# The end of a token mixer: attention tiles squared in the loop, one square root for two norms, two output units woven together

## The chip, the cores and the metric

The kernel runs on one core of a Trainium2 chip. Its time is the device time of one execution, in microseconds (us). Before the change the median of 3 runs is 2298.76 us (2297.86 to 2298.85).

## What is computed

Two transformer-like blocks run one after the other on 512 tokens of width 1024, in float32. The change lies in the second block's token mixer, at its end:

```python
def token_mixer(h, ...):
    z = h @ w_in                                   # u (pool), q, k, v
    pool_out = pool_mix(u, w_pool, pool_scale)     # 4 groups of 128 channels, windows 2, 4, 8, 16
    attn_out = swa_with_sinks(q, k, v, sinks)      # 8 heads of 64, window 128, 4 tiles of 128 channels
    y = concatenate([rms_norm_2(pool_out, g_pool), rms_norm_2(attn_out, g_attn)])
    return y @ w_out                               # 1024 x 1024
def rms_norm_2(x, g):
    return x * rsqrt(mean(x * x, axis=-1) + 1e-6) * g
```

Before it come the first block and a feed-forward layer (FFN), and after it a second FFN.

## The kernel before

Activations lie with channels on the 128 partitions and the 512 tokens along the free axis, so a tensor of width 1024 is 8 tiles of 128x512. Each engine has its own hand-written instruction stream; they meet in semaphores.

**Units.** A weight matrix is cut into units of 128 output channels. A unit has 24 matmuls of 512 columns: for each of 8 input tiles k the products (w_hi, a_hi), (w_hi, a_lo) and (w_lo, a_hi), since each float32 operand is split into a high and a low part (L620). ScalarE (ACT) makes w_hi from w_raw (L1165, `hi`) and VectorE (DVE) makes w_lo (L1727, `lo`). The two buffers of each part alternate, so unit n+2 can be split only when unit n has left TensorE (PE). Results alternate between the two banks of `pg`; a unit begins when the one two before it has been read. SyncE (SP) loads w_raw four units ahead.

**The attention loop.** Sixteen blocks s (4 head pairs i by 4 token blocks n) run through a pipeline of 16 + 3 steps. In step s PE does `scores(s)` (L1101), `turn(s-2)` (transposes, L1112), `values(s-3)` (L1125), and in the first 15 steps a third of one of the five units in `MFILL`, the last of which, ("mu", 0), makes the pooling input `up[:, 0]`. DVE does `bias(s)` (L2343 to L2351), `normed(s-1)` (L2357 to L2363) and every fourth step copies a finished attention tile from PSUM to `mo[:, 4+i]` (L2398, semaphore `oat`). ACT does `prob(s)` (Exp, L1650 and L1652) and `pt_copy(s-2)` (L1658). The pooling windows are summed by GpSimd (POOL, L2495), the differences `wd[:, g]` are made by DVE in `means(g)` (L2370 to L2374), PE multiplies by the pooling weights in `pooled(g)` (L645), and ACT scales the result into `mo[:, g]` (L1662) and squares it (L1182). Group 0 is the last: `means(0)` in step 16, and PE's and ACT's `pooled(0)` behind the loop.

**The end.** Norm 6 is that of the four pooled tiles, norm 7 that of the four attention tiles. ACT squares, POOL adds (L2425), PE sums over channels (`token_sums`, L651: the sum tile as weights against one column of ones, 16 instructions), ACT takes the root (L1187), DVE the reciprocal (L1739), PE spreads it over the partitions (`spread`, L658, 8 instructions), DVE copies it to `rstd` (L1743), scales the tiles (L2403), ACT makes a_hi (L1684, L1688) and DVE a_lo (L1784). Then PE runs the output units ("mo", 0) to ("mo", 7), whose results ACT squares (L1208) and stores (L1692).

Of the kernel before, what the change touches and what calls it, by code (L numbers as in the profile page):

```python
# [17 lines left out]
ALU = mybir.AluOpType  # L18
# [101 lines left out]
def build(nc, a, out):  # L120

    ctx = ExitStack()
    with ctx:
# [478 lines left out]
        def _(pe):  # L602
# [540 lines left out]
            pooled(0)  # L1143

            norm(6)
            norm_out(6)
            norm(7)
            norm_out(7)
            for t in range(KT - 2):
                unit(("mo", t), ready=None if t else fresh("out"))  # L1150
# [7 lines left out]
        def _(act):  # L1158
# [507 lines left out]

            for s in range(16 + 3):
                if s < 16:
                    prob(s)
                if 0 <= s - 2 < 16:  # L1670
                    pt_copy(s - 2)
                if s < 15 and s % 3 == 2:
                    after(MFILL[s // 3])
                for k in MAUX.get(s, []):
                    if k[0] == "yp":
                        pooled(k[1])
            pooled(0)
            root(6)
            for i in range(PT_):
                act.wait_ge(S("oat"), i + 1)  # L1680
                square(7, i, mo[:, PT_ + i])
            for t in range(PT_):
                act.wait_ge(S("mh"), t + 1)
                act.activation(a_hi[:, t], mo[:, t], ACT.Copy).then_inc(S("a_hi"), 1)  # L1684
            root(7)
            for t in range(PT_, KT):
                act.wait_ge(S("mh"), t + 1)
                act.activation(a_hi[:, t], mo[:, t], ACT.Copy).then_inc(S("a_hi"), 1)  # L1688
            for t in range(KT - 2):
                unit_out(act, ("mo", t))  # L1690
                full_square(2, t, bank(("mo", t)))
                act.activation(hb2[:, t], bank(("mo", t)), ACT.Copy, scale=v("mix_post", t)).then_inc(S("evA"), 1)  # L1692
                after(("mo", t))
# [28 lines left out]
        def _(dve):  # L1722
# [11 lines left out]
            def recip(nu, parts_=(0, 1), src=nb):  # L1734
# [9 lines left out]
                dve.wait_ge(S("rstd"), nu + 1)  # L1744
# [632 lines left out]
            MEANS = {7: 3, 10: 2, 13: 1, 16: 0}  # L2377
            for s in range(16 + 3):
# [6 lines left out]
                if s < 15 and s % 3 == 2:  # L2385
                    key = MFILL[s // 3]
                    evac(key, zq[:, 1 + key[1]] if key[0] == "mq" else up[:, key[1], PW:])
                if s % 3 == 0 and 0 < s < 16:
# [10 lines left out]
            for nu, t0, at_ in ((6, 0, 50), (7, PT_, 54)):  # L2399
                recip(nu)  # L2400
                for t in range(t0, t0 + PT_):
                    g = at_ + t - t0
                    dve.scalar_tensor_tensor(mo[:, t], mo[:, t], gate_p[:, g:g + 1], rstd[:], ALU.mult, ALU.mult)\  # L2403
                        .then_inc(S("mh"), 1)
                for t in range(t0, t0 + PT_):
                    low("out", t, mo[:, t])
# [12 lines left out]
        def _(pool):  # L2419
# [82 lines left out]
            for nu in (6, 7):  # L2502
                adds(nu)
# [75 lines left out]
```

## Time and profile before

| | |
|---|---|
| median of 3 runs | 2298.76 us |
| the profiled execution: its time, its span | 2289.16 us, 2287.3 us |
| PE busy | 2197.5 us (96%) |
| DVE busy | 1281.6 us (56%) |
| ACT busy | 826.8 us (36%) |
| POOL busy | 199.5 us (9%) |
| mean granted TensorE clock | 0.975 of full |

The span is the time from the first to the last instruction of one profiled execution; moments below are us from its start. A matmul's busy time is that of a pipelined instruction, so successive ones overlap: the distance from start to start is the rate.
### The profile page before, as it was taken

What the parts mean: (1) busy time and instruction counts of PE and PEld (TensorE: products, weight loads), DVE (VectorE), ACT (ScalarE), POOL (GpSimd) and SP (SyncE); (2) the same over time, 40 slices, a digit from 0 to 9 for tenths busy, and PEclk for the clock granted to TensorE, in tenths of its full rate; (3) what the DMA queues carried; (4) which work ended last, traced back from release to release, by engine and by line L of the source; (5) the groups of instructions that cost most, each with busy time, mean ns of one, the idle gap of its engine ahead of it and who ended that gap; (6) DMA issues with size and microseconds to landing.
All of it is one profiled execution on the core that took longest, in us unless ns stands there. A gap on an engine that the chain in (4) does not pass through costs nothing.

```text
span 2287.3 us, 34911 instructions
## 1 busy us (share of the span) xinstructions
PE 2197.5 (96%) x14254; PEld 1835.3 (80%) x14254; DVE 1281.6 (56%) x1899; ACT 826.8 (36%) x1273; POOL 199.5 (9%) x142
## 2 busy tenths in 40 slices
PE   6998999998999999999999999999999889999998
PEld 5877777787788878888888888888888579888887
DVE  4788899987555555444443454444127835444413
ACT  4345433345354233332322353232234544233222
POOL 0100222211213101000000100000000210000000
PEclk9999999999999999999999989999999989999999
DMA  4242111121011224333332323323322112333331
GB/s 157 77 138 65 44 55 43 57 73 58 29 48 57 66 92 155 92 98 95 104 105 91 116 59 93 101 92 112 101 68 69 44 50 65 101 92 101 107 102 50
DMA packets 56203, 189.88 MB, mean 83 GB/s; under 512 B 6289, under 2 KB 8721, under 8 KB 56081
## 3 DMA queue, kind: packets, MB, share of 16 engines
q1 hardware_dynamic: 53200, 182.88, 25.1%
q10 hardware_dynamic: 2880, 5.24, 0.6%
q8 instruction: 92, 1.51, 0.3%
q14 instruction: 31, 0.25, 0.0%
HBM read 178.66 MB, written 9.44 MB: 82 GB/s over the span
## 4 chain that ended last, share of the span: by engine, by line
PE 82%; DVE 14%; ACT 2%; issue 1%; DMA 0%; SPq 0%; DVEq 0%; ACTq 0%
PE pg L620 70%; PE pC L874 3%; DVE cpad L1805 3%; DVE oT L1805 2%; DVE w_lo L1727 2%; PE pB L651 1%; DVE sacc L1921 1%; PE pB L874 1%; PE pC L658 1%; ACT w_hi L1165 1%; PE pA L698 1%; PE pB L658 1%; PE pB L682 0%; DVE a_lo L1784 0%; DVE en L2031 0%
## 5 line engine op out<-in xcount | busy, mean ns | idle before, releaser
L620 PE MATMUL pg<-a_hi,w_hi 128*128 128x512 f32 (+1 forms) x1984 | 776.2, 391 | 15.3 <-DVE a_lo L1784 4.8
L620 PE MATMUL pg<-a_hi,w_lo 128*128 128x512 f32 (+1 forms) x1984 | 767.5, 387 | 0.0
L620 PE MATMUL pg<-a_lo,w_hi 128*128 128x512 f32 (+1 forms) x1984 | 766.5, 386 | 0.0
L1727 DVE TENSOR_TENSOR w_lo<-w_raw,w_hi 128x1024 fp32r<-128x1024 f32 (+3 forms) x299 | 386.5, 1293 | 405.5 <-ACT w_hi L1165 404.0
L1165 ACT ACTIVATE w_hi<-w_raw 128x1024 fp32r<-128x1024 f32 (+3 forms) x299 | 329.6, 1102 | 631.4 <-PE pg L620 621.6
L620 PEld LDWEIGHTS pg<-a_hi,w_hi 128*128 128x128 f32 x1984 | 378.4, 191 | 93.4 <-issue 9.8
L620 PEld LDWEIGHTS pg<-a_hi,w_lo 128*128 128x128 f32 x1984 | 377.5, 190 | 72.8 <-issue 1.2
L620 PEld LDWEIGHTS pg<-a_lo,w_hi 128*128 128x128 f32 x1984 | 378.3, 191 | 70.1 <-issue 0.7
L620 PE MATMUL pg<-h_hi,w_hi 128*128 128x512 f32 (+1 forms) x572 | 215.7, 377 | 0.6 <-DVE w_lo L1727 0.6
L620 PE MATMUL pg<-h_hi,w_lo 128*128 128x512 f32 (+1 forms) x572 | 214.5, 375 | 0.0
L620 PE MATMUL pg<-h_lo,w_hi 128*128 128x512 f32 (+1 forms) x572 | 212.4, 371 | 0.0
L2183 DVE TENSOR_TENSOR tmp<-pg,rstd 128x512 f32<-128x512 f32 x66 | 45.6, 691 | 188.6 <-PE pg L620 188.6
L620 PEld LDWEIGHTS pg<-h_hi,w_lo 128*128 128x128 f32 x572 | 107.3, 188 | 21.3
L620 PEld LDWEIGHTS pg<-h_lo,w_hi 128*128 128x128 f32 x572 | 107.4, 188 | 20.4
L620 PEld LDWEIGHTS pg<-h_hi,w_hi 128*128 128x128 f32 x572 | 107.5, 188 | 19.2 <-DVE w_lo L1727 1.0
L2437 POOL TENSOR_TENSOR ls<-lc,consts 128x512 f32<-128x512 f32 x48 | 74.6, 1560 | 455.0 <-ACT lc L1465 397.5
L2482 POOL TENSOR_TENSOR acc<-acc,sq 128x512 f32<-128x512 f32 x22 | 29.7, 1352 | 818.1 <-ACT sq L1208 818.1
L1805 DVE SCALAR_TENSOR_TENSOR cpad<-cpad,vec 128x512 f32<-128x512 f32 x120 | 95.2, 853 | 0.1
L1536 ACT ACTIVATE h_hi<-tmp 128x512 f32 (+1 forms) x66 | 41.7, 632 | 131.7 <-DVE tmp L2187 131.7
L2425 POOL TENSOR_TENSOR acc<-acc,sq 128x512 f32<-128x512 f32 x22 | 32.3, 1468 | 550.9 <-ACT sq L1182 550.6
L2192 DVE TENSOR_TENSOR h_lo<-tmp,h_hi 128x512 f32 (+1 forms) x66 | 45.7, 692 | 58.3 <-ACT h_hi L1536 58.3
L1921 DVE SCALAR_TENSOR_TENSOR sacc<-pad,swt,sacc 128x512 f32<-128x512 f32 x96 | 75.8, 789 | 3.4
(353 smaller groups left out, 2314.7 us busy)
## 6 DMA issues: line engine op xcount, KB each, us to landing
w_raw<-in_w_gu SPq DMA_DIRECT2D x132, 512.0 KB, 3.5
w_raw<-in_w_in SPq DMA_DIRECT2D x74, 512.0 KB, 3.5
w_raw<-in_w_dn SPq DMA_DIRECT2D x48, 704.0 KB, 4.1
spill_g<-tmp ACTq DMA_DIRECT2D x16, 256.0 KB, 2.0
w_raw<-in_w_co SPq DMA_DIRECT2D x8, 512.0 KB, 3.6
w_raw<-in_w_do SPq DMA_DIRECT2D x8, 512.0 KB, 4.3
w_raw<-in_w_wo SPq DMA_DIRECT2D x8, 512.0 KB, 4.1
w_raw<-in_w_pg SPq DMA_DIRECT2D x8, 512.0 KB, 4.3
```

The lines of the kernel that those rows point to most:

```text
L620: ins = pe.matmul(dst[:, cols], w_of(w, n % 2, k), b(k)[:, cols], start=first and q == 0, stop=last and q == len(todo) - 1)
L658: ins = pe.matmul(dst[:, c * P:(c + 1) * P], factors[:, c:c + 1].to_broadcast([P, P]), ident, start=True, stop=True)
L874: ins = pe.matmul(dst[s, j, :], lhs[s, j, :], id64[s, :] if rhs is None else rhs[s, j, :], start=True, stop=True)
L1165: act.activation(w_hi[:, n % 2, 0:c], w_raw[:, n % 4, 0:c], ACT.Copy).then_inc(S("w_hi"), 1)
L1536: act.activation(h_hi[:, m] if isinstance(i, int) else h_hi[:, bass.ds(m, 1)].rearrange("p a n -> p (a n)"), tmp2[:], ACT.Copy).then_inc(S ...
L1727: dve.tensor_tensor(w_lo[:, n % 2, 0:c], w_raw[:, n % 4, 0:c], w_hi[:, n % 2, 0:c].bitcast(F32), ALU.subtract).then_inc(S("w_lo"), 1)
L1805: ins = dve.scalar_tensor_tensor(y, src, w, y, ALU.mult, ALU.add)
L1921: ins = dve.scalar_tensor_tensor(y, src, w, y, ALU.mult, ALU.add)
L2183: dve.tensor_tensor(tmp2[:], bu, rstd[:], ALU.mult).then_inc(S("evD"), 1)
L2192: dve.tensor_tensor(at_m(h_lo), tmp2[:], at_m(h_hi).bitcast(F32), ALU.subtract)\
L2425: pool.tensor_tensor(acc[:], acc[:], sq[:, t % 2, :], ALU.add).then_inc(S("add"), 1)
L2437: pool.tensor_tensor(ls[:, lv % 2].rearrange("p (d h) c -> p d h c", d=2), lc[:].rearrange("p (d h) c -> p d h c", d=2), mask, ALU.mult)\
```

## The change

ACT squares attention tile i into `zq[:, i]` inside the loop (steps 7, 11, 15, and the last one behind it), and POOL adds the first three there. ACT runs a Sqrt of a constant behind the last Exp. `means(0)` moves one step earlier on DVE, ahead of a weight split; `pooled(0)` moves ahead of `turn(15)` on PE and behind `pt_copy(15)` on ACT. Both norms' sums lie side by side in one PSUM tile, with one root and one reciprocal of 128x8, and two spreads into two PSUM banks (`nb`, `na`), from which DVE scales without the copy to `rstd`. Scaling and a_lo alternate tile by tile. Units ("mo", 0) and ("mo", 1) run side by side: tile k of the first, then tile k - 3 of the second. The weight split that waits for ("mo", 0) comes ahead of that unit's squaring.

```diff
@@ -1140,14 +1140,23 @@
                     rotate(2)
                 for k in MAUX.get(s, []):
                     (rotate if k[0] == "rp" else pooled)(k[1])
-            pooled(0)
+                if s == 16:
+                    pooled(0)
 
             norm(6)
-            norm_out(6)
-            norm(7)
-            norm_out(7)
-            for t in range(KT - 2):
-                unit(("mo", t), ready=None if t else fresh("out"))
+            pe.wait_ge(S("add"), AD[7] + PT_ - 2)
+            pe.wait_ge(S("osq"), PT_)
+            token_sums(nb[:, NC:2 * NC], (zq[:, 0, :], zq[:, PT_ - 1, :])).then_inc(S("nsum"), 1)
+            pe.wait_ge(S("recip"), turn_of(7))
+            for i, dst in enumerate((nb, na)):
+                spread(dst, nst[:, 1, NC * i:NC * i + NC]).then_inc(S("nout"), 1)
+            for k in range(KT + 3):
+                if k < KT:
+                    unit(("mo", 0), part=(3 * k, 3 * k + 3), ready=fresh("out"))
+                if k >= 3:
+                    unit(("mo", 1), part=(3 * (k - 3), 3 * (k - 3) + 3))
+            for t in range(2, KT - 2):
+                unit(("mo", t))
             late_units(2, [("mo", KT - 2), ("mo", KT - 1)], 9, 22)
             ffn("2", 8, None)
             half_sums(3, 1)
@@ -1664,9 +1673,16 @@
                 ev_wait(act, ("yp", g))
                 square(6, PT_ - 1 - g, mo[:, g])
 
+            def head_square(i):
+                act.wait_ge(S("oat"), i + 1)
+                act.wait_ge(S("qk2"), i + 1)
+                act.activation(zq[:, i], mo[:, PT_ + i], ACT.Square).then_inc(S("osq"), 1)
+
             for s in range(16 + 3):
                 if s < 16:
                     prob(s)
+                if s == 15:
+                    act.activation(nst[:, 0, 0:NC], eps_t[:, 0:NC], ACT.Sqrt)
                 if 0 <= s - 2 < 16:
                     pt_copy(s - 2)
                 if s < 15 and s % 3 == 2:
@@ -1674,23 +1690,25 @@
                 for k in MAUX.get(s, []):
                     if k[0] == "yp":
                         pooled(k[1])
-            pooled(0)
-            root(6)
-            for i in range(PT_):
-                act.wait_ge(S("oat"), i + 1)
-                square(7, i, mo[:, PT_ + i])
-            for t in range(PT_):
-                act.wait_ge(S("mh"), t + 1)
-                act.activation(a_hi[:, t], mo[:, t], ACT.Copy).then_inc(S("a_hi"), 1)
-            root(7)
-            for t in range(PT_, KT):
+                if s in (7, 11, 15):
+                    head_square((s - 7) // 4)
+                if s == 17:
+                    pooled(0)
+            head_square(PT_ - 1)
+            act.wait_ge(S("nsum"), sums_of(7))
+            act.activation(nst[:, 0, 0:2 * NC], nb[:, 0:2 * NC], ACT.Sqrt, scale=1.0 / (P * PT_), bias=eps_t[:, 0:1])\
+                .then_inc(S("root"), 2)
+            for t in range(KT):
                 act.wait_ge(S("mh"), t + 1)
                 act.activation(a_hi[:, t], mo[:, t], ACT.Copy).then_inc(S("a_hi"), 1)
             for t in range(KT - 2):
                 unit_out(act, ("mo", t))
+                if t == 0:
+                    after(("mo", t))
                 full_square(2, t, bank(("mo", t)))
                 act.activation(hb2[:, t], bank(("mo", t)), ACT.Copy, scale=v("mix_post", t)).then_inc(S("evA"), 1)
-                after(("mo", t))
+                if t:
+                    after(("mo", t))
 
             def taken_late(t, h):
                 b = bank(("mo", t) + (("late",) if h else ()))
@@ -1741,7 +1759,7 @@
                     return
                 dve.wait_ge(S("nout"), turn_of(nu))
                 dve.tensor_copy(rstd[:], src).then_inc(S("rstd"), 1)
-                dve.wait_ge(S("rstd"), nu + 1)
+                dve.wait_ge(S("rstd"), nu + 1 - 2 * (nu > 7))
 
             def half_recip(p, h):
 
@@ -2374,7 +2392,7 @@
                 dve.tensor_tensor(wd[:, g, 0:16], tmp1[:, 0:16], u[:, 0:16], ALU.subtract).then_inc(S("wd"), 1)
                 dve.wait_ge(S("wd"), PT_ - g)
 
-            MEANS = {7: 3, 10: 2, 13: 1, 16: 0}
+            MEANS = {7: 3, 10: 2, 13: 1}
             for s in range(16 + 3):
                 if s < 16:
                     bias(s)
@@ -2385,6 +2403,8 @@
                 if s < 15 and s % 3 == 2:
                     key = MFILL[s // 3]
                     evac(key, zq[:, 1 + key[1]] if key[0] == "mq" else up[:, key[1], PW:])
+                if s == 15:
+                    means(0)
                 if s % 3 == 0 and 0 < s < 16:
                     after(MFILL[s // 3 - 1])
                 for k in MAUX.get(s, []):
@@ -2396,14 +2416,16 @@
                     i = (s - 3) // NB
                     dve.wait_ge(S("values"), s - 2)
                     dve.tensor_copy(mo[:, PT_ + i], pc2[:, i % 2]).then_inc(S("oat"), 1)
-            for nu, t0, at_ in ((6, 0, 50), (7, PT_, 54)):
-                recip(nu)
-                for t in range(t0, t0 + PT_):
-                    g = at_ + t - t0
-                    dve.scalar_tensor_tensor(mo[:, t], mo[:, t], gate_p[:, g:g + 1], rstd[:], ALU.mult, ALU.mult)\
-                        .then_inc(S("mh"), 1)
-                for t in range(t0, t0 + PT_):
-                    low("out", t, mo[:, t])
+            dve.wait_ge(S("root"), turn_of(7))
+            dve.wait_ge(S("nout"), turn_of(6) - 1)
+            dve.reciprocal(nst[:, 1, 0:2 * NC], nst[:, 0, 0:2 * NC]).then_inc(S("recip"), 2)
+            for t in range(KT + 1):
+                if t < KT:
+                    dve.wait_ge(S("nout"), turn_of(6 + t // PT_))
+                    dve.scalar_tensor_tensor(mo[:, t], mo[:, t], gate_p[:, 50 + t:51 + t], na if t // PT_ else nb,
+                                             ALU.mult, ALU.mult).then_inc(S("mh"), 1)
+                if t:
+                    low("out", t - 1, mo[:, t - 1])
             for t in range(KT - 2):
                 after(("mo", t))
             half_recip(2, 0)
@@ -2499,8 +2521,11 @@
                         ins.then_inc(S("wadd"), 1)
                         pool.wait_ge(S("wadd"), n_add)
                 ins.then_inc(S("win"), 1)
-            for nu in (6, 7):
-                adds(nu)
+            adds(6)
+            for i in range(1, PT_ - 1):
+                pool.wait_ge(S("osq"), i + 1)
+                pool.wait_ge(S("add"), AD[7] + i - 1)
+                pool.tensor_tensor(zq[:, 0], zq[:, 0], zq[:, i], ALU.add).then_inc(S("add"), 1)
             for p in (2, 3):
                 full_adds(p)
```

## Rows read from the trace of the kernel before

**Rows 1.** The page: busy time of the engines, share of the span, instructions.
```profile
PE 2197.5 (96%) x14254; PEld 1835.3 (80%) x14254; DVE 1281.6 (56%) x1899; ACT 826.8 (36%) x1273; POOL 199.5 (9%) x142
```

**Rows 2.** The chain that ended last, in order of time, mixer's end: start, us, what.
```profile
1828.16 1.12 PE pB L1112 x4
1829.28 1.96 PE pC L1125 x16
1831.24 2.00 PE pg L645 x2
...
1834.73 1.93 PE pB L651 x16
1836.68 0.27 ACT nst L1187
...
1837.21 2.09 PE pB L658 x8
```

**Rows 3.** The timeline of PE: start, us, line, tile, count, idle time before.
```profile
1736.85 1.05 PE L658 MATMUL pA<-consts,nst 128*128 128x128 f32 x8
...
1840.78 0.59 PE L651 MATMUL pB<-consts,acc 128*128 128x1 f32 x2 [1.50 <-POOL acc L2425]
...
1847.55 0.77 PE L620 MATMUL pg<-a_hi,w_hi 128*128 128x512 f32 x1
...
1849.83 0.63 PE L620 MATMUL pg<-a_hi,w_lo 128*128 128x512 f32 x1
...
1860.39 0.39 PE L620 MATMUL pg<-a_hi,w_hi 128*128 128x512 f32 x1
```

**Rows 4.** The timeline of ACT, the same columns; the first two lines are from the FFN.
```profile
1698.11 1.28 ACT L1561 ACT_TABLE_LOAD   x1
1699.40 0.20 ACT L1561 ACTIVATE nst<-gate_p 128x4 f32<-128x4 f32 x1
...
1826.26 1.17 ACT L1658 ACTIVATE ptb<-pB 128x512 f32<-128x512 f32 x2
...
1834.64 1.28 ACT L1187 ACT_TABLE_LOAD   x1
...
1844.39 0.26 ACT L1187 ACTIVATE nst<-pB,gate_p 128x4 f32<-128x4 f32 x1 [0.47 <-PE pB L651]
...
1856.21 1.06 ACT L1165 ACTIVATE w_hi<-w_raw 128x1024 fp32r<-128x1024 f32 x1
```

**Rows 5.** The timelines of DVE and POOL.
```profile
1824.02 1.11 DVE L2351 TENSOR_TENSOR sml<-sml,nsink 128x2 f32<-128x2 f32 x1
...
1831.35 0.69 DVE L2398 COPY mo<-pC 128x512 f32<-128x512 f32 x1 [2.34 <-PE pC L1125]
...
1848.66 2.74 DVE L2403 SCALAR_TENSOR_TENSOR mo<-mo,gate_p,rstd 128x512 f32<-128x512 f32 x4
1851.32 2.49 DVE L1784 TENSOR_TENSOR a_lo<-mo,a_hi 128x512 fp32r<-128x512 f32 x4
...
1822.43 2.69 POOL L2425 TENSOR_TENSOR acc<-acc,sq 128x512 f32<-128x512 f32 x2
```

**Rows 6.** DVE's groups by form: scaling from PSUM (count, busy us, mean ns).
```profile
L1893 DVE SCALAR_TENSOR_TENSOR oT<-oT,gate_p,pB 128x512 f32<-128x512 f32 x4 | 3.0, 743 | 1.0 <-PE pB L658 1.0
```

**Rows 7.** Busy us of each engine by stretch, then granted clock.
```profile
1823.20:1826.10 2.90, 0.00 (x0) 0.00 (x0) 2.76 (x8) 1.08 (x5) 1.77 (x2) 1.00 0.00 0
1826.20:1833.20 7.00, 6.76 (x34) 3.88 (x34) 3.39 (x9) 1.82 (x5) 0.00 (x0) 0.53 0.24 75
1833.50:1836.80 3.30, 1.92 (x16) 1.86 (x16) 0.00 (x0) 2.50 (x4) 0.00 (x0) 1.00 0.00 0
...
1840.30:1847.00 6.70, 4.76 (x21) 4.68 (x22) 5.46 (x9) 2.78 (x5) 0.43 (x1) 0.50 0.01 2
1850.60:1860.50 9.90, 9.77 (x43) 7.72 (x42) 4.43 (x7) 3.52 (x6) 0.00 (x0) 1.00 0.11 14
1729.00:1735.00 6.00, 6.00 (x53) 6.00 (x53) 4.56 (x13) 4.49 (x12) 0.00 (x0) 1.00 0.00 0
```

## The prediction

> **What bounds the kernel now.** I read the page first: TensorE is busy 96% of the span [rows 1], so only stretches in which it waits, or works that could be done beside other work, can give time. The chain that ended last, in order of time, shows where the mixer's end leaves the plain matmuls [rows 2]: from the last transposes (1828.16) it goes through the attention values, the pooling product, 16 channel sums, a root, 8 spread instructions, and then through DVE's scaling and splitting. The timeline of PE gives the two ends of the stretch [rows 3]: the second norm's sums start at 1840.78, unit ("mo", 0) at 1847.55 and unit ("mo", 2) at 1860.39. The latter is my finish line: from there on both kernels do the same, bound by PE, so what the change gains or loses there is what it is worth. The stretches by clock [rows 7] say at which rate PE works: half clock (0.53 mean) from 1826.2 to 1833.2, after 2.9 us (1823.2 to 1826.1) in which PE did nothing; full from 1833.5 to 1836.8; 0.50 again in 1840.3 to 1847.0; full from 1850.6.
>
> **The change, part by part.** I follow the new chain from ACT at 1826.26, where `pt_copy(13)` begins now [rows 4].
>
> 1. Sqrt of a constant, ahead of that copy. It draws the table load out of the end, where it lay beside PE's sums (load at 1834.64, sums until 1836.68, [rows 2, 4]) and cost nothing, into a place where PE waits for the copy. Load 1.28 and Sqrt 0.20, 0.03 between them [rows 4]: the copy starts at 1827.77 and, with 0.60 (half of the pair's 1.17), ends at 1828.37. After the load at 1698.11 the Sqrt started at 1699.40, so nothing but the load itself is paid [rows 4].
> The Trainium skill ("ScalarE: Activation LUTs", section "What ACT_TABLE_LOAD costs") adds a drain of about 1380 ns to each load; by its figure the sum below would be 1.4 us later. This trace has 0.01 us between the end of the load and the Sqrt, and disagrees.
> 2. `values(13)` 0.98 (half of 1.96, rows 2), then `pooled(0)`, which now stands ahead of `turn(15)`: 2.00 at half clock, then the transposes 1.12 and values(14) and (15) 1.96 [rows 2]. With 0.05 for the handoff: 1829.4, 1831.4, 1832.5, 1834.5. Before, all of this ended at 1833.24. So the loop's end is 1.3 us later: the copy, which started at 1826.26, starts 1.5 later, and small gaps of PE close.
> `means(0)`, three DVE instructions of about 1 us, now delays `normed(15)`. Its cover is `pooled(0)` on PE: `turn(15)` isn't wanted until 1831.4, and DVE would be through at about 1829.3. The weight split behind it serves ("mo", 1), which starts ten us later.
> POOL's two new adds, 1.34 each [rows 5], start at about 1825.2 and after the third square, at about 1829. In rows 5 a DVE instruction of 128x2 took 1.11 us, from 1824.02 to 1825.13, and POOL's two adds ended at 1825.12: DVE stood until they were done. Two such stands of up to 1.3 us put the end of `normed(15)` at 1831.2 at the latest, still in the cover. Cost 0; without the cover 1.3 to 2.6. The Trainium skill has the same in "GPSIMD Engine Reference" (Specifications): SBUF interfaces are shared with VectorE for instructions with two SBUF inputs; by it the sum would be the same, as those stands are counted.
> The squares in steps 7 and 11, 0.6 each, fill gaps of ACT; at step 11 at most 0.1 reaches PE. I take 0. New waits hold little: behind ACT's wait for a copied attention tile stands `pt_copy(14)`, but that tile is done by then; behind POOL's wait for the third square stands only its own next add; and SP's load of the unit's weights four ahead, which waits for the delayed split of ("mo", 1), is a us later for a unit wanted 20 us on.
> 3. Copy of the last attention tile 0.11 + 0.69 [rows 2, 5], its square 0.60 + 0.05: 1835.95. PE has done norm 6's sums by then: they start at 1834.55, behind pooled square and values, 1.95 at full clock [rows 2]. Norm 7's follow at once at 1836.5. Here is an unknown: the same 16 instructions took 3.6 at half clock (1840.78 to 1844.39, rows 3 and 4). I take 3.6, because both earlier cases of sparse work on PE ended at half clock [rows 7]: 1840.1. The low end is 1.95.
> 4. One root and one reciprocal, 0.53 until the spread (1836.68 to 1837.21, rows 2): 1840.65. First spread 2.09: 1842.75. At full clock it would be 1.05 [rows 3]. The second spread runs beside DVE.
> 5. DVE scales from PSUM, 0.743 for this form [rows 6], no `rstd` copy (0.7 saved, twice). First a_lo: 0.74 + Copy 0.60 + 0.62 + handoffs 0.1 = 2.1: 1844.85, when the second spread ends too. Then one tile per 0.685 + 0.62 + 0.03 = 1.34 (2.74 and 2.49 for four, rows 5).
> 6. The woven units. Until a_lo(3), 4.0 us later (1848.9), PE has three matmuls per 1.34, 1.3 at half clock (0.44 to 0.46 each, 1847.55 to 1849.83, rows 3) and 0.7 at full: either fits. From there it has six per tile, 1.37 at full clock (9.90 us for 43 recorded matmuls gives 0.23, rows 7), just DVE's pace: five groups, 6.85, and nine matmuls of ("mo", 1) alone, 2.05. Unit ("mo", 2) starts at 1857.8.
> Its weights: ("mo", 0) ends at about 1855.3, w_hi 1.06 and w_lo 1.23 [rows 4, 5] make 1857.6. It fits with 0.2 to spare; the reordering on ACT (split ahead of squaring) is what pays for this. If it didn't fit, 0.6 for the square would show as a wait.
>
> The sum: 1860.39 - 1857.8 = 2.6 us saved. The gain is in the overlap of ("mo", 0) and ("mo", 1) with DVE and in the one root fewer; half of it is paid back at the loop's end and in sums that don't overlap. The profiled execution would go from 2289.16 to 2286.6 (span 2284.7). The median of the runs lies 9.6 above that execution, and I carry the difference over: 2298.76 - 2.6 = 2296.2.
>
> **Rivals.**
> - *Full clock from the sums on.* The 16 instructions take 1.95 instead of 3.6 and the spread 1.05 instead of 2.09: 2.7 less, 2293.5. For it: the denser work before (values to 1834.5 without a gap), and full clock between 1833.5 and 1836.8 [rows 7]. Against it: the clock fell after those very sums in the kernel before. Chance 0.18.
> - *Slower: the clock stays at half through the woven units.* Half clock costs 0.21 for each of the 39 matmuls from 1848.9 on, 8.3 in all: 5.7 over before, 2304.5. It decides from the 13th of them: if the clock rises later than 1854.3, the change loses. For it: the first nine matmuls come three at a time with waits at full clock. Against: in 1729 to 1735, equally broken work (matmuls of 256 columns with sums between them) held 1.00, and ("mo", 0) got full clock at 1850.25 after 2.7 us [rows 3, 7]. Chance 0.04.
> - *The table switch has a drain after all*, 1.4 more: 2297.6. Against it the rows above. Chance 0.05.
> - *The change doesn't do what it says*: the loop's end loses more than the cover holds (DVE stands by POOL, `normed(15)` late, the weights of ("mo", 2) late), together up to 2.6: 2298.8, no gain. Chance 0.05.
>
> **How the numbers follow.** The forecast, with its clock as before, 0.68; its own range is 2295.0 to 2297.6 (the clock's rise at 1833.4 or earlier in the values gives 0.4 to 1.2; its rise only at 1851 costs 0.9; contention 0.5). About 0.2%, 4.6 us, is what a measurement can tell from no change; the forecast's 2.6 is 0.11% and lies within. The range for 8 in 10 takes in the fast clock at one end and the drain at the other: 2293.4 to 2298.0. Faster by over 0.2% needs a time under 2294.2, the first rival: 0.18. Slower, over 2303.4, the second: 0.04. Within: 0.78.
>
> **What would show it.** In the profile after: a table load at about 1826.4 and PE's wait for `pt_copy(13)` of about 1.5 us; `pooled(0)` on PE ahead of the last transposes; one root of 128x8 at about 1840; two spreads of 8; L2403's scaling and the splits alternating 1.34 us apart; the first woven matmul at about 1845, ("mo", 2) at about 1857.8; granted clock 0.5 from about 1837 to 1847 or later. The prediction is wrong if the clock's stretches differ from these, since 16 sums and 39 matmuls hang on them, or if PE waits for DVE at `turn(15)`.

## The result: 7.8 us less by the first set of runs, of which the profiles show 3.5 at the mixer's end

The kernel after takes 2289.01 us (median of 8 runs, 2287.48 to 2294.03) against 2298.31 for the kernel before (8 runs, 2294.06 to 2299.47). The ratio is 0.9966 [0.9955, 0.9976], faster by 0.34%, which is 7.8 us of 2298.3 (the medians lie 9.3 apart, the means, 2297.8 and 2289.9, 7.9). The forecast was 2296.2 with a range down to 2293.4. The time lies below the range. A gain of over 0.2% is what I had given 0.18, as the first rival, but not by the way that rival had in mind, as shown below.

The profiled execution of the kernel after says something else: its time is 2291.1 us, 1.9 *more* than the profiled execution before (2289.16). The page of after:

```profile
span 2289.3 us, 34911 instructions
PE 2199.2 (96%) x14254; PEld 1835.6 (80%) x14254; DVE 1282.3 (56%) x1896; ACT 826.4 (36%) x1273; POOL 200.1 (9%) x142
```

Compared with [rows 1] nothing stands out. The page is too coarse for this change. What helps is a distance between two instructions that both kernels have. Up to the last scores (step 15, PE L1101) the change adds only two squares to the loop, and they cost nothing: from the first scores to the last it is 63.13 us before and 63.12 after. In step 15 the changed order begins. The start of unit ("mo", 2) is the finish line of the prediction. The timeline of PE after (start, us, instruction, count, idle time before and what ended it):

```profile
1826.82 1.02 PE L1101 MATMUL pA<-kz,qk 128*128 128x512 f32 x2
...
1832.48 1.12 PE L1112 MATMUL pB<-consts,sm 128*128 128x128 f32 x4 [3.84 <-DVE sm L2381]
1833.90 1.13 PE L1125 MATMUL pC<-ptb,vt 128*64 128x128 f32 x8 [0.30 <-ACT ptb L1667]
1834.96 2.07 PE L645 MATMUL pg<-wd,c 128*128 128x512 f32 x2
1836.83 1.06 PE L1112 MATMUL pB<-consts,sm 128*128 128x128 f32 x4
1837.82 1.65 PE L1125 MATMUL pC<-ptb,vt 128*64 128x128 f32 x16
1839.86 0.35 PE L651 MATMUL pB<-consts,acc 128*128 128x1 f32 x2 [0.40 <-issue]
...
1841.64 2.92 PE L651 MATMUL pB<-consts,zq 128*128 128x1 f32 x16
1845.27 2.07 PE L658 MATMUL pB<-consts,nst 128*128 128x128 f32 x8 [0.71 <-DVE nst L2421]
1847.13 1.91 PE L658 MATMUL pA<-consts,nst 128*128 128x128 f32 x8
1849.66 0.47 PE L620 MATMUL pg<-a_hi,w_hi 128*128 128x512 f32 x1 [0.61 <-DVE a_lo L1802]
...
1862.33 0.43 PE L620 MATMUL pg<-a_hi,w_hi 128*128 128x512 f32 x1
```

From the first to the last of these lines it is 35.51 us. In the kernel before it was 39.07: from 1821.32, where its last scores start, to 1860.39 [rows 3]. So the mixer's end is 3.56 us shorter, where I had said 2.6. But the last scores themselves start 5.50 later, and behind the finish line both kernels have the same 427.0 us. The two give 1.94 (5.50 - 3.56), and the span of the profiled execution is 2.0 longer. Of the 5.50, 5.45 are there already at 600 us, in the first block, where the two kernels have the same code: GpSimd's operation of the same group starts at 595.72 before and at 601.17 after. Two questions follow: what is the gain made of, and what moves the last scores?

### The profile page after: what moved, and what is told of

The parts are those of the page before. It is cut to its first block, busy times and chain, and to the rows that moved or that the text cites. A ratio compares the mean times of both kernels' runs of the same rounds, so it can differ in the third digit from the quotient of the medians.

```text
span 2289.3 us, 34911 instructions
## 1 busy us (share of the span) xinstructions
PE 2199.2 (96%) x14254; PEld 1835.6 (80%) x14254; DVE 1282.3 (56%) x1896; ACT 826.4 (36%) x1273; POOL 200.1 (9%) x142
## 4 chain that ended last, share of the span: by engine, by line
PE 83%; DVE 11%; issue 3%; ACT 2%; DMA 0%; POOL 0%; SPq 0%; DVEq 0%; ACTq 0%; POOLq 0%
PE pg L620 70%; PE pC L874 3%; DVE oT L1823 2%; DVE w_lo L1745 1%; DVE cpad L1823 1%; PE pB L651 1%; DVE sacc L1939 1%; PE pB L874 1%; PE pC L658 1%; ACT w_hi L1174 1%; PE pA L698 1%; PE pB L658 0%; PE pA L890 0%; PE pB L682 0%; DVE a_lo L1802 0%
## 5 line engine op out<-in xcount | busy, mean ns | idle before, releaser
L2201 DVE TENSOR_TENSOR tmp<-pg,rstd 128x512 f32<-128x512 f32 x66 | 45.6, 691 | 188.6 <-PE pg L620 188.6
L2504 POOL TENSOR_TENSOR acc<-acc,sq 128x512 f32<-128x512 f32 x22 | 29.7, 1348 | 825.2 <-ACT sq L1217 825.2
L1823 DVE SCALAR_TENSOR_TENSOR cpad<-cpad,vec 128x512 f32<-128x512 f32 x120 | 89.5, 807 | 0.1
L2196 DVE TENSOR_TENSOR tmp<-pg,rstd 128x512 f32<-128x512 f32 x66 | 45.6, 692 | 55.0 <-PE pg L620 54.9
```

Of the source, the lines that this page charges most:

```text
L1823: ins = dve.scalar_tensor_tensor(y, src, w, y, ALU.mult, ALU.add)
L2196: dve.tensor_tensor(tmp1[:], bg, rstd[:], ALU.mult).then_inc(S("evD"), 1)
L2201: dve.tensor_tensor(tmp2[:], bu, rstd[:], ALU.mult).then_inc(S("evD"), 1)
L2504: pool.tensor_tensor(acc[:], acc[:], sq[:, t % 2, :], ALU.add).then_inc(S("add"), 1)
```

## The experiments

All distances below are from the start of the last scores to the start of unit ("mo", 2), called the mixer's end, and from there to the end of the span, called the rest.

**The same kernels again.** No edit.

> The kernel before, unchanged, for a second profile and against itself. Two theories of why the runs moved by 0.34% (7.8 us) while the two profiled executions show 3.6 us at the mixer's end (39.07 us from the start of the last scores to the start of unit ("mo", 2), against 35.51). Theory A, the clock's lottery: the profiled execution of before (2289.16 us) was one with few stretches of half clock; over executions of the same code the stretches in the untouched parts vary, and the mixer's end itself is worth 3 to 4 us. Then this run's profile has 38 to 40 us for the mixer's end, 5 us or more of difference from the first profile in untouched stretches, and the ratio to before is 1.000 with a wide interval. Theory B, the mixer's end is usually slower than in that one profile: then this profile has 42 us or more there.

> The kernel after the change, for a second profile. Theory A: 0.9985 (0.997 to 0.9995) of before with enough runs, mixer's end 34.5 to 36.5 us. Theory B: 0.9966 again, and mixer's end still about 35.5 us.

> The kernel before, a third profile: mixer's end 39.1 us. The time behind it 427.0 if that belongs to the kernel, another of the three values if it's drawn.

> The kernel after the change, a third profile and a second fair set of runs. If the total is the mixer's end and nothing else: 0.9985 (0.997 to 1.0000) of before, mixer's end 35.4 to 35.7 us. If the first set's 0.9966 is the kernel's: 0.9955 to 0.9975. The time behind the mixer's end: 427.0 again if the stretch of half clock there belongs to the kernel; 428.3 or 430.2 if it's drawn.

Measured: the mixer's end took 39.09 and 39.03 in the kernel before, 35.60 and 35.52 in the kernel after; the rest 426.9 to 427.1 in all four. The distances repeat within 0.1 us. The ratios tell less, since their intervals are about as wide as the effect: 1.0003 [0.9992, 1.0015] for the kernel before against itself, and 0.9984 [0.9971, 0.9998] and 0.9988 [0.9975, 1.0000] for the kernel after. The last scores of the kernel before start at 1820.44 in one execution and at 1829.97 in the other, with identical code. The stretches of those two executions show how (core's busy time of each engine with instruction counts, then granted clock, DMA share, GB/s). The first is the one with 1820.44:

```profile
200.00:620.00 420.00, 382.37 (x4110) 323.86 (x4112) 354.71 (x535) 173.41 (x288) 82.41 (x54) 0.96 0.16 53
...
228.00:238.00 10.00, 8.54 (x58) 7.68 (x59) 5.83 (x14) 5.40 (x6) 0.00 (x0) 0.99 0.01 2
```

and the one with 1829.97:

```profile
200.00:620.00 420.00, 380.95 (x3945) 322.75 (x3943) 349.68 (x530) 171.66 (x286) 80.23 (x53) 0.95 0.16 52
...
228.00:238.00 10.00, 8.44 (x40) 7.78 (x39) 2.11 (x4) 2.48 (x3) 0.00 (x0) 0.51 0.01 2
```

From 228 to 238 PE is about equally busy in both, and has 0.99 of its clock in one and 0.51 in the other: the stretch of half clock there ends at 228 in the earlier execution (10 us long) and at 238 in the later (17 us). Added up over windows of 1 us up to 620, the missing share of the clock comes to 17.0 us in the earlier and 25.6 us in the later. GpSimd's timeline shows the same operation of the first block (L2437, the first of each group) on either side. First the earlier execution, then the later one:

```profile
239.65 3.36 POOL L2437 TENSOR_TENSOR ls<-lc,consts 128x512 f32<-128x512 f32 x2 [160.10 <-ACT lc L1465]
...
594.79 2.54 POOL L2437 TENSOR_TENSOR ls<-lc,consts 128x512 f32<-128x512 f32 x2 [31.36 <-ACT lc L1465]
```

```profile
244.31 3.36 POOL L2437 TENSOR_TENSOR ls<-lc,consts 128x512 f32<-128x512 f32 x2 [162.65 <-ACT lc L1465]
...
604.34 2.53 POOL L2437 TENSOR_TENSOR ls<-lc,consts 128x512 f32<-128x512 f32 x2 [31.49 <-ACT lc L1465]
```

The lag is 4.66 us at 240 and 9.55 at 595, and then stays: 9.53 at the last scores. So it arises in the first 600 us, over 1200 us before the change, and 8.6 of it (25.6 - 17.0) is the clock; the other 0.9 is not accounted for. The Trainium skill ("TensorE: Matmul & The Clock Gate", "Part 1: The HAM clock gate") says that the number of matmuls at half clock varies from run to run of one and the same kernel; these two executions agree with it, with 8.6 of the 9.5 us of difference.

Over all profiles of this study the last scores start between 1820.4 and 1832.9. 130 later runs of the kernel before, on four chips, have a mean of 2293.7 us with a standard deviation of 3.2 and a spread of 2287.6 to 2300.5; the means of the sets on single chips lie between 2293.3 and 2294.2. 24 later runs of the kernel after have 2291.0 (deviation 3.6), 2.7 less. The 8 runs before of the first set, with a mean of 2297.8, are high in that distribution.

**What each part gives.** Three kernels take one part back, and two more take back half of the change each.

*late_table*: no Sqrt of a constant in step 15.

```diff
-                if s == 15:
-                    act.activation(nst[:, 0, 0:NC], eps_t[:, 0:NC], ACT.Sqrt)
```

> After, without the Sqrt of a constant in step 15: the table load falls to the root. My reading: the last Exp's end to pt_copy(13) shrinks by 1.5 us, so the loop's end and the sums come 1.3 us sooner, and the load of 1.28 then lies beside PE's 32 sums, hidden as before the change, if ACT is idle there (it was for 3.8 us): mixer's end 1.0 to 1.5 us shorter than after_again's. The rival: the loop's end is bound by DVE (normed(15), held up by GpSimd), and nothing changes (within 0.3 us).

Measured: 36.37, which is 0.8 longer and not 1.0 to 1.5 shorter; ratio 1.0001 [0.9990, 1.0013]. The timeline of ACT in this kernel:

```profile
1842.40 0.60 ACT L1667 ACTIVATE ptb<-pB 128x512 f32<-128x512 f32 x1 [3.44 <-PE pB L1112]
...
1848.93 1.28 ACT L1697 ACT_TABLE_LOAD   x1 [3.48 <-PE pB L651]
1850.22 0.27 ACT L1697 ACTIVATE nst<-pB,gate_p 128x8 f32<-128x8 f32 x1
```

The loop's end is sooner, but by 0.2 and not by 1.3: norm 6's sums start 12.80 after the last scores instead of 13.04. Load and Sqrt take 1.5 at their own place, but without them the next thing binds, the last transposes but one, `turn(14)`, which wait for DVE's scaling in both kernels (until 5.68 and 5.66 after the last scores). That is in part the rival of the expectation, a loop's end bound by DVE. The load now stands behind ACT's wait for PE's sums (3.48 idle) and is paid in full, 1.28, between sums and root. In the kernel before it lay beside the sums [rows 4]. The Sqrt of a constant is thus worth 0.8 here.

*no_weave*: ("mo", 0) and ("mo", 1) one after the other.

```diff
-            for k in range(KT + 3):
-                if k < KT:
-                    unit(("mo", 0), part=(3 * k, 3 * k + 3), ready=fresh("out"))
-                if k >= 3:
-                    unit(("mo", 1), part=(3 * (k - 3), 3 * (k - 3) + 3))
-            for t in range(2, KT - 2):
+            unit(("mo", 0), ready=fresh("out"))
+            for t in range(1, KT - 2):
```

> After, but with units ("mo", 0) and ("mo", 1) one behind the other. The first is then paced by DVE (1.26 us per tile) and ends 0.7 us behind the last a_lo, and the second takes 5.4 more: mixer's end 1.5 to 2.5 us longer than after_again's. If the weaving gives nothing, under 0.3 us.

Measured: 37.34, 1.8 longer, as expected; ratio 0.9995 [0.9983, 1.0006].

*pooled_late*: PE's `pooled(0)` behind the loop, `means(0)` in step 16.

```diff
-                if s == 16:
-                    pooled(0)
+            pooled(0)
...
-            MEANS = {7: 3, 10: 2, 13: 1}
+            MEANS = {7: 3, 10: 2, 13: 1, 16: 0}
```

> After, with means(0) and pooled(0) back at their old places. The last transposes come a us sooner, but the pooling product, its copy and its square then end the loop: sums start 1.5 to 2 us later, and the mixer's end is 0.7 to 2 us longer than after's 35.5. If the move of the pooled tile gave nothing, under 0.3.

Measured: 37.99, 2.5 longer, beyond the 2 that I allowed; ratio 1.0005 [0.9995, 1.0015]. In it norm 6's sums start 14.2 after the last scores instead of 13.0. The clock falls at 15.5 after the last scores, as in after, and that is now in the middle of the first sums, so that the second sums take 3.55 instead of 2.92.

The three prices (0.8, 1.8, 2.5) add up to more than the 3.5 of the whole change, so they overlap. In all three kernels the rest is longer as well: 428.8, 428.3 and 428.3 us instead of 427.0.

*front_only* and *back_only*: the change in two halves. The first keeps the squares in the loop, the early Sqrt and the early pooled tile, with the end of before (two roots, `rstd`, plain units); in it PE's second sums also wait for DVE's first copy to `rstd`. The second has the loop of before and the end of after (its edit against before, in part):

```diff
-            norm_out(6)
-            norm(7)
-            norm_out(7)
-            for t in range(KT - 2):
-                unit(("mo", t), ready=None if t else fresh("out"))
+            pe.wait_ge(S("add"), AD[7] + PT_ - 2)
+            pe.wait_ge(S("sq"), SQ[7] + PT_)
+            token_sums(nb[:, NC:2 * NC], (acc[:], sq[:, (PT_ - 1) % 2, :])).then_inc(S("nsum"), 1)
...
```

> Half of the change: squares of the attention tiles in the loop, Sqrt in step 15, pooled(0) sooner; but two roots one behind the other, the copy to rstd, four scalings then four splits, and the output units one behind the other, as before. My reading: the second root hangs on DVE, which must finish eight operations for norm 6 first, so early squares gain little: mixer's end 37.5 to 39 us (39.1 before, 35.5 after). The rival: the gain lies in the early squares, and this has 36.5 or less.

> The other half: one root and one reciprocal for both norms, scaling from PSUM, scaling and splits alternating, woven units; but the loop as before, with the attention squares and GpSimd's adds behind the pooled norm's sums (the table loaded there by a Sqrt of a constant). My reading: now everything waits for the attention sums at about 19.4 us from the last scores, and the first a_lo comes at about 27.8: mixer's end 40 to 41.5 us, slower than before's 39.1. The rival: the merged root and the weave give the gain alone, 36.5 or less.

Measured: front_only 38.23 (0.8 under before), ratio 1.0014 [1.0003, 1.0026]; back_only 41.16 (2.1 over before), ratio 1.0020 [1.0007, 1.0034]. Neither half is the gain: together they give 3.5. The merged root waits for *both* norms' sums. With the attention squares still behind the loop, both spreads wait for them (the first starts 23.65 after the last scores, 18.45 in after); with the squares in the loop but two roots, the second norm's chain still stands behind the first (its sums start at 18.48, 14.82 in after). Both halves also lose in the rest: 430.1 and 428.4 us instead of 427.0.

**DVE's stands.** Some of DVE's instructions take longer beside an add of POOL, until that add has ended, as in [rows 5]: I say that they stand. *pool_early*: POOL's first new add goes ahead of the pooling window of group 0, where I took it to disturb nothing.

```diff
+                if g == 0:
+                    pool.wait_ge(S("osq"), 2)
+                    pool.tensor_tensor(zq[:, 0], zq[:, 0], zq[:, 1], ALU.add).then_inc(S("qadd"), 1)
```

> After, with only GpSimd's first add of the squares moved ahead of the last pooling window. The stall of DVE's scaling (1.50 instead of 0.62 us) goes, so turn(14) starts at 4.8 instead of 5.7 us from the last scores; but values(13) still waits for pt_copy(13) behind the table load, at 7.1, so the mixer's end stays at 35.5 us (within 0.3). The rival: the collision is on the path, and 0.9 us go.

> pool_early, a second profile. If its longer second stretch of half clock (13.7 us instead of 6.8) belongs to the kernel, the mixer's end is 36.8 us again; if it's drawn with the phase of the clock, 35.5.

Measured: 36.79 and 36.82, 1.3 *longer*, where 35.5 was expected; ratio 1.0014 [1.0001, 1.0028]. The step that it aims at works: `turn(14)` starts 4.79 after the last scores instead of 5.66. But the copy behind it waits for the table load, so norm 6's sums start where they did (13.05 against 13.04). The second sums, which start at 14.89, run wholly at half clock (3.56 long instead of 2.92), and the woven matmuls behind them begin at half clock as well:

```profile
1837.99 3.56 PE L651 MATMUL pB<-consts,zq 128*128 128x1 f32 x16
...
1846.65 0.77 PE L620 MATMUL pg<-a_hi,w_hi 128*128 128x512 f32 x1 [0.61 <-DVE a_lo L1802]
1847.21 0.63 PE L620 MATMUL pg<-a_lo,w_hi 128*128 128x512 f32 x1
```

The second profile repeats it (3.55, 0.77, 0.63), so it belongs to this kernel and isn't a draw. Counted from the last scores, the two stretches of half clock begin at 4.4 and 14.6, against 5.2 and 15.5 in after. But the last scores aren't a fixed mark in this kernel. The scores of steps 14 and 15 on PE, first in after, then in pool_early:

```profile
1822.25 1.02 PE L1101 MATMUL pA<-kz,qk 128*128 128x512 f32 x2
...
1826.82 1.02 PE L1101 MATMUL pA<-kz,qk 128*128 128x512 f32 x2
```

```profile
1817.76 1.02 PE L1101 MATMUL pA<-kz,qk 128*128 128x512 f32 x2
...
1823.10 1.02 PE L1101 MATMUL pA<-kz,qk 128*128 128x512 f32 x2
```

The distance is 4.57 in after and 5.34 in pool_early (5.33 in its second profile); it is 4.56 or 4.57 in every kernel without the moved add. What lies behind it is another stand. The moved add and, beside it, DVE's weight split in pool_early, then the same split in after:

```profile
1813.85 1.28 POOL L2515 TENSOR_TENSOR zq<-zq 128x512 f32<-128x512 f32 x1 [0.72 <-ACT zq L1679]
...
1813.92 2.30 DVE L1745 TENSOR_TENSOR w_lo<-w_raw,w_hi 128x1024 fp32r<-128x1024 f32 x1
```

```profile
1818.41 1.21 DVE L1745 TENSOR_TENSOR w_lo<-w_raw,w_hi 128x1024 fp32r<-128x1024 f32 x1
```

The split takes 2.30 instead of 1.21, and 0.77 of that reaches the last scores. Counted from the scores of step 14, the two stretches of half clock begin at the same moments in both kernels, 9.8 and 20.0. The clock's fall was not moved: PE's work came 0.8 later against it. Together with those 0.8, pool_early is 2.0 longer than after from the scores of step 14 to unit ("mo", 2).

**Order of the loop's end.** *both_moves* adds to pool_early a Sqrt one step later; *order_only* also sets the last weight split behind `normed(15)` and POOL's second add behind the last Exp.

```diff
+                if s == 16:
+                    act.activation(nst[:, 0, 0:NC], eps_t[:, 0:NC], ACT.Sqrt)
...
-                if s % 3 == 0 and 0 < s < 16:
-                    after(MFILL[s // 3 - 1])
+                if s % 3 == 0 and 0 < s < 15 or s == 16:
+                    after(MFILL[min(s // 3, 5) - 1])
...
+            pool.wait_ge(S("prob"), 16)
```

> After, with two changes of mine: the Sqrt of a constant one step later (step 16, behind pt_copy(14), where ACT was idle for 3.1 us), and GpSimd's first add of the attention squares ahead of the last pooling window instead of behind (where DVE's scaling of probabilities took 1.50 instead of 0.62 us for two instructions beside it). If these two stalls are what makes the loop's end 0.7 us later than before, values(13) starts at 5.6 instead of 7.1 us from the last scores, turn(15) at 8.8 to 9.5 instead of 10.0, and the mixer's end is 0.5 to 1.5 us shorter: 34 to 35 us. The rival: the half clock that PE's idle time brings eats it: within 0.3 of 35.5.

> both_moves, and two more: the weight split of the last filler unit behind normed(15) on DVE instead of ahead of it, and GpSimd's second add behind normed(15). At half clock PE itself is the bound from values(13) on (both_moves: transposes, values, pooling product and transposes follow each other without a gap), so DVE's earlier normed(15) gives nothing: 34.3 us, within 0.3.

Measured: 34.27 and 33.96 at the mixer's end, 1.2 and 1.6 under after, but 430.1 and 430.2 in the rest. Both kernels have the moved add, and with it a distance of 5.31 and 5.32 between the scores of steps 14 and 15: 0.8 of the gain was lost ahead of the last scores, and 0.5 and 0.8 are left. Ratios to before 0.9991 [0.9978, 1.0004] and 0.9991 [0.9977, 1.0004]. What the order gains is more than lost at the start of the second FFN. One stretch of each, first of after, then of order_only:

```profile
1902.00:1921.00 19.00, 19.00 (x124) 18.92 (x123) 13.91 (x37) 9.82 (x25) 0.00 (x0) 0.73 0.11 36
```

```profile
1904.00:1923.00 19.00, 19.00 (x96) 19.00 (x97) 12.67 (x34) 7.77 (x19) 0.00 (x0) 0.55 0.18 56
```

PE is busy throughout in both, yet 124 matmuls pass in one and 96 in the other: clock 0.73 against 0.55. Over the whole study the rest goes with the length at half clock there: 10.2 us with 427.0, 13.7 with 428.3 to 428.8, 17.1 with 430.1 and 430.2. It repeated in every kernel that was profiled twice or more. So the rest isn't a constant that a forecast may leave out. Why one order gets the longer stretch stays open.

**Filling PE's waits.** *filled* is order_only with matmuls whose results nobody reads, into `na`, while PE would wait: 12 ahead of `turn(14)`, 3 ahead of norm 6's sums, 3 ahead of the spreads. *after_filled* sets 16, 2 and 3 of them into the kernel after.

```diff
+            def busy(n):
+                k = U.at[("mo", 0)]
+                for _ in range(n):
+                    pe.matmul(na, w_hi[:, k & 1, 0:P], a_hi[:, 0, :], start=True, stop=True)
...
+                if s == 16:
...
+                    busy(12)
```

> order_only, with matmuls of 512 columns whose result nobody reads, issued by PE where it waits: 12 ahead of turn(14), 3 ahead of the norms' sums, 3 ahead of the spreads. If the half clock from 5.7 us after the last scores comes from PE's idle 3.0 us (2.96 in the profile) and nothing else, the clock stays at full there, the transposes, values and pooling product take half as long, and the loop's end comes 2 to 3 us sooner; if the spreads are at full clock too, another us: mixer's end 30.5 to 32.5 us, and 0.9965 to 0.998 of before over many runs. The rival: the clock falls anyway (sums don't count as work) and the fillers cost their own time: 34 to 35.5.

> filled again. Mixer's end 31.0 to 31.3 us, 0.9965 to 0.998 of before, and 0.9975 to 0.9992 of after_third's median beside it. If the first result (0.9974) was a draw: over 0.9985.

> After, with such fillers alone: 16 ahead of turn(14), 2 ahead of the sums, 3 ahead of the spreads. The loop's end is then bound by the table load (values(13) at 7.1), DVE's normed(15) at 9.7 and ACT, not by PE: I expect values(13) to start at 7.1 and the last transposes at 9.7 to 10, the values to end 0.5 us sooner, and a mixer's end of 34 to 35 us. The rival: as much as filled gains over order_only.

Measured: filled 31.06 and 31.07, with the rest at 427.0; ratios 0.9974 [0.9962, 0.9987] and 0.9968 [0.9953, 0.9983]. 20 runs have a mean of 2287.2 us against 2293.7 for before and 2291.0 for after. It is the best version of the study and beats both kernels. Its PE timeline (fillers are L1133), and then a stretch of it in the form of [rows 7]:

```profile
1833.92 3.01 PE L1133 MATMUL pA<-a_hi,w_hi 128*128 128x512 f32 x12
1836.99 0.66 PE L1112 MATMUL pB<-consts,sm 128*128 128x128 f32 x4
...
1838.36 1.12 PE L645 MATMUL pg<-wd,c 128*128 128x512 f32 x2
...
1843.87 1.93 PE L651 MATMUL pB<-consts,zq 128*128 128x1 f32 x16
1845.66 0.94 PE L1133 MATMUL pA<-a_hi,w_hi 128*128 128x512 f32 x3
1846.51 1.73 PE L658 MATMUL pB<-consts,nst 128*128 128x128 f32 x8
```

```profile
1833.90:1846.70 12.80, 12.37 (x87) 9.43 (x86) 6.70 (x18) 7.05 (x16) 4.04 (x3) 1.00 0.14 42
```

The last transposes and the values, which took 1.06 to 1.13 each in after, take 0.60 to 0.66; `pooled(0)` 1.12 instead of 2.07; the second sums 1.93 instead of 2.92. The granted clock is 1.00 from the first filler into the first spread, where order_only and after have their first stretch at 0.50. filled also has the moved add and its 0.8 ahead of the last scores. What each of the three groups of fillers gives was not tested. after_filled gets 34.93, only 0.6 under after, and the rest rises to 430.2; ratio 0.9993 [0.9976, 1.0009]. Its 16 fillers take 3.92 us and its first stretch of half clock is gone too, but PE then waits: 0.73 for ACT's copy behind the table load and 1.04 at `turn(15)` for DVE's scaling. With that half clock gone, the order of ACT and DVE is the limit, as expected.

**How distances and ratios agree.** Mixer's end and rest add up to 466.0 us in before. The other kernels differ from that by -3.5 (after), -7.9 (filled), +2.3 (front_only), +3.6 (back_only), +0.3 (pooled_late), -0.4 (no_weave), -0.8 (late_table), -1.6 (both_moves), -1.8 (order_only) and -0.9 (after_filled). Divided by 2294 these give 0.9985, 0.9966, 1.0010, 1.0016, 1.0001, 0.9998, 0.9997, 0.9993, 0.9992 and 0.9996, all inside the intervals that the runs gave, except the very first of after (0.9966 [0.9955, 0.9976]). pool_early is the other that falls out: -0.9 by distances, 0.9996, and 1.0014 [1.0001, 1.0028] by runs. But the four kernels with the moved add have 0.8 more ahead of the last scores, which these sums leave out. With it they are -0.1 (pool_early, 1.0000, just under its interval), -0.8 (both_moves, 0.9996), -1.0 (order_only, 0.9995) and -7.1 (filled, 0.9969).

## Why the prediction was wrong, step by step

Times from the start of the last scores:

| step | predicted | measured |
|---|---|---|
| 1 `pt_copy(13)` behind load and Sqrt | 6.45 | 6.45 |
| 2 `pooled(0)` starts | 8.1 | 8.14 |
| 2 `turn(15)` starts | 10.1 | 10.01 |
| 2 values(15) end | 13.2 | 12.65 |
| 3 second sums start, length | 15.2, 3.6 | 14.82, 2.92 |
| 4 first spread starts | 19.3 | 18.45 |
| 5 pace per tile of scaling and split | 1.34 | 1.26 |
| 6 first woven matmul | 23.5 | 22.84 |
| 6 unit ("mo", 2) starts | 36.5 | 35.51 |

*Step 1.* The table load on ACT came where it was said, with no drain behind it:

```profile
1831.87 1.28 ACT L1685 ACT_TABLE_LOAD   x1
1833.16 0.20 ACT L1685 ACTIVATE nst<-gate_p 128x4 f32<-128x4 f32 x1
1833.27 0.58 ACT L1667 ACTIVATE ptb<-pB 128x512 f32<-128x512 f32 x1
```

1831.87 + 1.28 is 1833.15, and the Sqrt starts 0.01 later. The price was right, but the consequence not quite: by late_table only 0.2 of it reaches norm 6's sums, since DVE's scaling held PE anyway. The Trainium skill ("ScalarE: Activation LUTs", "What ACT_TABLE_LOAD costs") has about 1380 ns of drain more; the measurement decides against it here. That rival is out.

*Step 2.* The cover held. DVE stood by POOL's adds, as in [rows 5], in three places: at the end of `bias(15)` in both kernels (L2369, L2351 before), at the start of `normed(15)` (L2375) beside the second new add, and in what I hadn't named, the scaling of `normed(14)` (L2381) beside the first. The timelines of DVE and then of POOL:

```profile
1829.52 1.11 DVE L2369 TENSOR_TENSOR sml<-sml,nsink 128x2 f32<-128x2 f32 x1
...
1830.93 1.50 DVE L2381 TENSOR_SCALAR sm<-sm,sml 128x256 f32<-128x256 f32 x2
...
1834.50 1.23 DVE L2375 TENSOR_TENSOR sml<-sml 128x2 f32<-128x2 f32 x1
...
1835.96 0.62 DVE L2381 TENSOR_SCALAR sm<-sm,sml 128x256 f32<-128x256 f32 x2
```

```profile
1827.93 2.68 POOL L2447 TENSOR_TENSOR acc<-acc,sq 128x512 f32<-128x512 f32 x2
1830.75 1.26 POOL L2528 TENSOR_TENSOR zq<-zq 128x512 f32<-128x512 f32 x1
1834.45 1.27 POOL L2528 TENSOR_TENSOR zq<-zq 128x512 f32<-128x512 f32 x1 [2.43 <-ACT zq L1679]
```

The same scaling takes 1.50 beside POOL's add, which ends at 1832.01, and 0.62 alone. `turn(14)` was 0.87 later for it than in pool_early, but `values(13)` behind it waited for the copy, which stood behind the table load, anyway. The end of `normed(15)` lay under `pooled(0)`, so PE did not wait at `turn(15)`.

*Steps 3 and 4, the mis-sized term.* The values and the second sums were charged at half clock; the clock was full from 12.1 to 15.5 after the last scores. The stretches of after:

```profile
1832.32:1838.62 6.30, 5.83 (x26) 3.56 (x27) 4.13 (x9) 3.22 (x7) 1.27 (x1) 0.50 0.24 83
1839.02:1841.42 2.40, 2.00 (x23) 1.79 (x19) 0.69 (x1) 1.34 (x3) 0.00 (x0) 1.00 0.00 0
1842.42:1848.82 6.40, 5.69 (x27) 5.54 (x26) 1.61 (x3) 0.90 (x3) 0.00 (x0) 0.50 0.00 0
1849.22:1855.82 6.60, 5.32 (x20) 3.51 (x21) 6.60 (x12) 3.32 (x6) 0.00 (x0) 1.00 0.00 0
```

The values' end ran at full clock, and the second sums started 0.4 sooner than said. Of these sums the first part did too: 2.92, between the 1.95 and 3.6 that I had as bounds (0.7 saved). Two terms were too small: sums to spread took 0.71 and not 0.53, and from the first spread's end to the first woven matmul it was 2.3 and not 2.1. The units behind gave 0.3 by their pace (1.26 instead of 1.34). Together this is the 1.0 by which the finish line was missed.

The clock fell at 15.5 after the last scores in the kernel before too, where the first sums were just done [rows 2, 7]. So the fall kept its moment, and the change moved the work under it; what brings it at that moment stays open. The first rival, full clock from the sums on, didn't occur in after: the spread took 2.07, at 0.50. The second rival didn't either: the woven matmuls had 1.00 from 1849.22. It half occurred in pool_early, where they began at half clock. My argument against it leaned on a row that doesn't carry it: from 1729 to 1735 PE was busy 6.00 of 6.00 us [rows 7], so that work wasn't broken by waits as the woven units are.

*Steps 5 and 6.* The gain in the overlap was there, 1.8 by no_weave. The weights of ("mo", 2) were ready at 1862.21 (w_lo from 1860.98, 1.23 long), and the unit started at 1862.33: 0.12 to spare, where 0.2 was said.

*The step that failed.* It is the last of the sum: "The median of the runs lies 9.6 above that execution, and I carry the difference over". That treats one profiled execution and a median of three runs as two fixed readings of one kernel. They were two draws: the profiled execution before (2289.16) was a short one, the three runs (2297.86 to 2298.85) long ones. Their difference belongs to neither kernel: in after, the profiled execution (2291.1) lies 2.1 *above* the median of its set (2289.01), where the sum needs it 9.6 below. From a mean of 2293.7 the same sum would have read 2293.7 - 2.6 = 2291.1, and the 24 later runs of after have 2291.0. That this fits to 0.1 is luck: the 2.6 should have been 3.5, and 24 runs with a deviation of 3.6 fix a mean to 0.7. The range failed for the same reason: it was made of the costs at the mixer's end alone (2293.4 to 2298.0), and left out that the reference itself could lie 4 us off. "About 0.2%, 4.6 us, is what a measurement can tell from no change" was too confident as well: for the same two kernels the first set gave 0.9966 and the later ones 0.9984 and 0.9988, 4 to 5 us apart.

What stays open: 8 runs with a mean of 2297.8 are 4.1 over the later mean of before, more than three times the 1.1 that a deviation of 3.2 gives for a mean of 8. Chance alone is a poor account of that, and whether that set met another condition, on its chip or otherwise, no run here can show.

## What to carry to other kernels

When total times of one kernel scatter by several us, read a local change as the distance between two fixed instructions around it, in several profiles, and add the distance from there to the end. Make sure that the first of them is fixed: here a variant moved it by 0.8, and only the distance to the instruction ahead of it showed that. Don't build a forecast on the difference between one profiled execution and a few runs. A change ahead of broken work on TensorE must be checked together with the clock that follows it: in pool_early a delay of 0.8 us was 2.0 at the finish line, as the same work met the half clock sooner, and cheap matmuls in PE's waits gave more (2.9 us at the mixer's end, order_only to filled) than any further reordering (0.8).

## What the runs showed of the hardware that I had not expected

- Identical code has, in the first 600 us, stretches of half clock of different number and length from one execution to the next (0.99 or 0.51 from 228 to 238), which makes 8.6 of 9.5 us of difference.
- In the stretch studied here, by contrast, the clock falls at the same moments in every profile: 9.8 (but for the kernels with fillers, where this fall is gone) and 20.0 to 20.1 after the scores of step 14. Moving PE's work by 0.8 didn't move them.
- 16 one-column sums back to back kept PE busy without a gap, and the clock still fell to half in them (2.92 in after, 3.56 in pool_early); with fillers ahead they had full clock to their end (1.93).
- An automatic table load can stand behind the wait of the instruction that needs it (3.48 idle, then 1.28).
- A scaling with a single tensor input on DVE (L2381) stood until GpSimd's add ended too: 1.50 instead of 0.62. A weight split did so as well: 2.30 instead of 1.21.
